# The modulation's scale in eight pieces by output channel, and the opening unit on x*scale with its rstd at eviction

## The chip, the cores and the metric

The kernel runs on one core of one Trainium2 chip, in one launch. The metric is the device time of the launch in microseconds, the median of the runs of a kernel.

## The reference

A transformer block with adaptive normalization (a first block over 256 tokens and 256 context tokens, D = 1024), followed by a second block with sparse attention. All arithmetic is float32. What matters here is the modulation and the first feed-forward:

```
mod_lat = (silu(c) @ w_mod + b_mod)            # 9 chunks of 1024: ml[0] shift, ml[1] scale, ml[2] gate, ...
mod_ctx = (silu(c_ctx) @ w_mod + b_mod)        # the same for the context tokens
x  = x  + 0.5 * ml[2] * swiglu(modulate(rms_norm(x,  norm1_g), ml[0], ml[1]), ffn1_w_in, ffn1_w_out)
cx = cx + 0.5 * mc[2] * swiglu(modulate(rms_norm(cx, norm1_g), mc[0], mc[1]), ffn1_w_in, ffn1_w_out)
modulate(h, shift, scale) = h * (1 + scale) + shift
swiglu(h, w_in, w_out): a, b = split(h @ w_in); (silu(a) * b) @ w_out
```

`w_mod` is 1024 x 9216 float32; one chunk of it (the scale, the shift) is 4 MiB.

## The kernel before

**Layout.** Features lie on the 128 partitions: `x` is [128, 8 chunks, 512], where columns 0 to 255 are the tokens and 256 to 511 the context tokens. Every instruction stream is written by hand, one per engine, with semaphores between them; each engine works strictly in the order of its stream.

**Units.** All large products are made of "units": one unit has 1 MiB of weights (1024 inputs x 256 outputs, loaded to `raw` by one DMA of the SyncE queue). ScalarE rounds it to `w_hi` (L524, in two halves), VectorE makes `w_lo = raw - w_hi` (L991, in two halves), and TensorE multiplies with three products per tile: w_hi*x_hi, w_hi*x_lo, w_lo*x_hi (L1799 to L1801). For 512 columns a unit has 8 chunks (`kc`) of six 512-column products. `w_hi`, `w_lo` and `raw` have two buffers, so unit k + 2 is prepared while unit k + 1 is multiplied. The two outputs of a unit lie in two banks of `ps_u` and are read at "eviction"; `drained` counts evictions, and unit k + 2 waits for that of unit k. Units 0 to 7 are the first eight of `ffn1`, each with a pair of tiles a, b of the swiglu.

**Modulation.** A chunk of `w_mod` comes as four "quarters" of 1 MiB (`mods`, slots `mod_slots` in `wide_scr` and `scr`), a quarter being 256 inputs x all 1024 outputs. For the first two chunks, the scale and then the shift, TensorE multiplies each quarter with silu(c), silu(c_ctx) by eight 256-column products (`mod`, L1764) into one bank; after the fourth, VectorE turns the bank (`modulation`, L1033) and adds the bias. The other seven chunks ride in later units: VectorE multiplies and adds them (`mod_products`, L1021 and L1024).

**The opening.** SyncE loads x (two DMAs), three quarters of the scale, unit 0's weights, the fourth quarter, the four quarters of the shift as slots come free, unit 1's weights. ScalarE squares x, GpSimd adds the squares of chunks 0 to 5 (L454), TensorE sums them over partitions (`stat_rows`, L1730), ScalarE and VectorE make rstd from it, TensorE spreads rstd over partitions (`spread`, L1747). Between these TensorE multiplies matrices of ones (`keep_busy_front`, L1863). Once the whole scale is there, VectorE makes `sq = x * scale * rstd` chunk by chunk (L1064), ScalarE `x_hi` from it (L614), VectorE `x_lo` (L1070), and unit 0 multiplies without the shift. The four shift quarters are multiplied inside unit 0, ahead of its chunks 1 to 4. What the shift adds to unit 0's outputs is a bias for each output: TensorE multiplies shift and unit 0's weights (`times_shift`, L1895, ahead of chunk 6), sums the parts inside unit 1 (L1903), and the bias enters at unit 0's eviction (`first_bias`, L636 and L1203). Unit 1 and all later ones take the shifted x: `x_hi` (L563) and `x_lo` (L1077) from `sq` and the shift.

**Afterwards** each unit of `ffn1` costs TensorE eight chunks, and VectorE two splits, the pair's product, and the products of one riding quarter.

## Time and profile before

| | before |
|---|---|
| median of 3 runs | 1256.49 us |
| lowest, highest | 1254.65, 1256.58 us |
| profiled execution, its own time | 1256.76 us |
| profiled execution, span | 1255.0 us |
| mean granted clock of TensorE | 0.996 of full speed |
| TensorE busy | 1239.7 us (99%) |
| VectorE busy | 888.6 us (71%) |
| ScalarE busy | 574.9 us (46%) |

The span is the stretch between the first and the last instruction in the trace; the own time of the execution has 1.8 us around it. Busy times of engines overlap. A granted clock of 1.00 is 2.4 GHz, 0.50 is 1.2 GHz.

### The profile page before, as it was taken

The numbers are of one execution on the slowest core, as the hardware profiler recorded it, in microseconds if no ns is written. First come the engines' busy times: TensorE is split into PE (matmuls) and PEld (weight loads), VectorE is DVE, ScalarE is ACT, GpSimd is POOL, SyncE is SP. The second block draws the span as 40 slices with busy tenths as digits, with TensorE's granted clock in tenths as the row PEclk, the third lists the DMA queues.
The fourth block names the chain that finished last, engine by engine and source line by source line (L and its number), as shares of the span: only waits on it lengthen the run. The fifth ranks groups of instructions, "written<-read, shape, count | busy, mean of one in ns | idle before, by whom it ended". The sixth has DMA issues, their size and how long they took to land.

```text
span 1255.0 us, 20607 instructions
## 1 busy us (share of the span) xinstructions
PE 1239.7 (99%) x7778; PEld 1093.1 (87%) x7778; DVE 888.6 (71%) x1395; ACT 574.9 (46%) x880; POOL 55.0 (4%) x65
## 2 busy tenths in 40 slices
PE   8999999999999999999999999999999999999998
PEld 7788888888888799988999888889999999888887
DVE  3887777777754765777666676767769977666765
ACT  3632123221234446554444654556475566554553
POOL 2000000000002000100001000000011301000001
PEclk8999999999999999999999999999999999999999
DMA  9565544455413234422445465544633334455542
GB/s 388 227 237 201 201 184 167 186 201 201 160 62 115 75 144 150 168 101 102 168 167 199 146 245 181 199 174 166 233 135 115 121 131 172 168 187 202 181 168 101
DMA packets 31826, 214.22 MB, mean 171 GB/s; under 512 B 3472, under 2 KB 4752, under 8 KB 7056
## 3 DMA queue, kind: packets, MB, share of 16 engines
q1 hardware_dynamic: 31184, 211.83, 46.0%
q10 hardware_dynamic: 576, 1.48, 0.3%
q8 instruction: 46, 0.75, 0.2%
q14 instruction: 20, 0.16, 0.0%
HBM read 212.24 MB, written 1.05 MB: 170 GB/s over the span
## 4 chain that ended last, share of the span: by engine, by line
PE 95%; DVE 2%; DMA 1%; issue 1%; ACT 0%; SPq 0%; DVEq 0%
PE ps_u L1801 28%; PE ps_u L1799 20%; PE ps_u L1800 19%; PE ps_u L1796 18%; PE ps_a L1718 1%; DMA scr<-in_mods 1%; PE ps_a L2001 1%; PE ps_a L1986 1%; PE ps_a L1764 1%; PE ps_a L1775 1%; PE ps_a L2190 1%; PE ps_a L1753 0%; PE ps_a L1730 0%; PE ps_a L1747 0%; DVE w_lo L991 0%
## 5 line engine op out<-in xcount | busy, mean ns | idle before, releaser
L524 ACT ACTIVATE w_hi<-raw 128x1024 fp32r<-128x1024 f32 x322 | 338.9, 1056 | 313.8 <-PE ps_u L1801 216.0
L991 DVE TENSOR_TENSOR w_lo<-raw,w_hi 128x1024 fp32r<-128x1024 f32 x322 | 393.4, 1223 | 121.0 <-ACT w_hi L524 120.5
L1801 PE MATMUL ps_u<-x_hi,w_lo 128*128 128x256 f32 (+1 forms) x1488 | 460.7, 310 | 0.0
L1799 PE MATMUL ps_u<-x_hi,w_hi 128*128 128x256 f32 (+1 forms) x1136 | 370.7, 326 | 2.5 <-DVE x_lo L1077 1.3
L1800 PE MATMUL ps_u<-x_lo,w_hi 128*128 128x256 f32 (+1 forms) x1072 | 344.2, 321 | 0.0
L1801 PEld LDWEIGHTS ps_u<-x_hi,w_lo 128*128 128x128 f32 x1488 | 282.6, 190 | 15.3
L1801 PE MATMUL ps_u<-h_hi,w_lo 128*128 128x256 f32 (+1 forms) x800 | 244.2, 305 | 0.0
L1799 PEld LDWEIGHTS ps_u<-x_hi,w_hi 128*128 128x128 f32 x1136 | 216.0, 190 | 25.9 <-issue 8.4
L1800 PEld LDWEIGHTS ps_u<-x_lo,w_hi 128*128 128x128 f32 x1072 | 203.9, 190 | 15.3 <-issue 0.5
L1801 PEld LDWEIGHTS ps_u<-h_hi,w_lo 128*128 128x128 f32 x800 | 151.6, 190 | 7.0
L1799 PE MATMUL ps_u<-h_hi,w_hi 128*128 128x256 f32 (+1 forms) x432 | 141.7, 328 | 0.4 <-DVE h_hi L1218 0.4
L1796 PE MATMUL ps_u<-h_hi,w_hi 128*128 128x512 f32 x368 | 129.5, 396 | 0.0
L1796 PE MATMUL ps_u<-x_hi,w_hi 128*128 128x512 f32 x352 | 122.7, 392 | 0.4 <-DVE x_hi L1077 0.4
L1800 PE MATMUL ps_u<-h_lo,w_hi 128*128 128x256 f32 (+1 forms) x368 | 122.9, 334 | 0.0
L1796 PE MATMUL ps_u<-x_lo,w_hi 128*128 128x512 f32 x256 | 90.8, 399 | 0.0
L1799 PEld LDWEIGHTS ps_u<-h_hi,w_hi 128*128 128x128 f32 x432 | 82.1, 190 | 8.4 <-issue 0.8
L1796 PEld LDWEIGHTS ps_u<-h_hi,w_hi 128*128 128x128 f32 x368 | 69.0, 188 | 16.5
L1796 PEld LDWEIGHTS ps_u<-x_hi,w_hi 128*128 128x128 f32 x352 | 65.8, 187 | 15.8 <-issue 1.0
L1800 PEld LDWEIGHTS ps_u<-h_lo,w_hi 128*128 128x128 f32 x368 | 69.9, 190 | 6.9
L1801 PE MATMUL ps_u<-x_lo,w_lo 128*128 128x256 f32 x256 | 71.8, 280 | 0.0
L1024 DVE SCALAR_TENSOR_TENSOR sq<-scr,sc_pad,sq 128x1024 f32<-128x1024 f32 x56 | 68.1, 1279 | 0.0
L1124 DVE TENSOR_TENSOR s<-ps_u,s 128x512 f32<-128x512 f32 x38 | 26.3, 692 | 49.2 <-ACT s L622 48.8
(293 smaller groups left out, 1216.0 us busy)
## 6 DMA issues: line engine op xcount, KB each, us to landing
raw<-in_stream SPq DMA_DIRECT2D x153, 1024.0 KB, 4.8
wide_scr<-in_mods SPq DMA_DIRECT2D x18, 1024.0 KB, 6.9
scr<-in_mods SPq DMA_DIRECT2D x18, 1024.0 KB, 6.9
raw<-in_stream SPq DMA_DIRECT2D x8, 768.0 KB, 4.0
x<-in_tokens SPq DMA_DIRECT2D x2, 1024.0 KB, 6.5
wide_scr<-in_cmp_w SPq DMA_DIRECT2D x8, 256.0 KB, 5.1
sq<-in_cmp_w SPq DMA_DIRECT2D x2, 1024.0 KB, 7.3
out<-x SPq DMA_DIRECT2D x4, 256.0 KB, 2.2
```

Of the source, the lines that this page charges most:

```text
L524: act.activation(w_hi[:, k % 2, cols], raw[:, k % 2, cols], ACT.Copy).then_inc(h_ready, 1)
L991: dve.tensor_tensor(w_lo[:, k % 2, cols], raw[:, k % 2, cols], w_hi[:, k % 2, cols].bitcast(F32), ALU.subtract).then_inc(l_ready, 1)
L1024: ins = dve.scalar_tensor_tensor(total_v, w[:, kc, :], by, total_v, ALU.mult, ALU.add)
L1124: dve.tensor_tensor(both, ps_u[:, b:b + 2, 0:S], both, ALU.add).then_inc(halves_summed, 1)
L1718: return pe.transpose(dst, src, ident[0:n, 0:n])
L1764: ins = pe.matmul(ps_a[rows, b, 0:MOD_COLS], sc_pad[:, 2 * quarter + kc, :], mod_slots[slot][:, lo:lo + MOD_COLS], start=(quarter == 0 and ...
L1775: ins = pe.matmul(ps_a[rows, MOD_BANKS[c], 0:MOD_COLS], one_col[:, v, :], mod_sums[:, c % 2, v, g * MOD_COLS:(g + 1) * MOD_COLS], start=(v ...
L1796: pe.matmul(ps_u[:, 2 * b + t, :], wh, both, start=(kc == 0), stop=False)
L1799: pe.matmul(dst, wh, xh, start=(kc == 0), stop=False)
L1800: pe.matmul(dst, wh, xl, start=False, stop=False)
L1801: ins = pe.matmul(dst, wl, xh, start=False, stop=(kc == span - 1))
L1986: ins = pe.matmul(ps_a[:, qt, :], q_cur[:, j, qt * P:(qt + 1) * P], k_all[:, g, :], start=True, stop=True)
```

## The change

The scale's weights are laid out by output channel: piece j of 0.5 MiB has all 1024 inputs of the 128 outputs of chunk j. Its products (`scale_piece`, eight of 128 columns) give chunk j of the scale alone; VectorE copies them (`piece_copy`), TensorE sums the four groups (`piece_sum`), VectorE makes (1 + scale) * gain for the chunk (`piece_scale`). Unit 0 takes `x * scale` without rstd (`first_hi`, `first_lo`), so that chunk j starts when piece j is through, and its two outputs are multiplied by rstd at eviction. The sums for rstd (now with GpSimd adding all eight chunks) and the spread of rstd move into unit 0, ahead of chunks 2 and 4; three of the shift quarters move to its chunks 5 to 7, the fourth and `times_shift` behind it. `x * scale * rstd` is made for unit 1 only, three chunks ahead of the shift and five between unit 1's `x_lo`. The DMA queue has the vectors, the identity, x, piece 0, half of unit 0's weights, pieces 1 to 3, the other half, pieces 4 to 7, the shift quarters and unit 1.

The core of the diff:

```diff
+            piece_load(0)
+            first_half(0, half_landed)
+            for j in range(1, 4):
+                piece_load(j)
+            first_half(1, raw_landed[0])
+            for j in range(4, KD):
+                piece_load(j)
             for u in range(4, MOD_FRONT):
-                sp.wait_ge(mod_done, u - 3)
+                sp.wait_ge(piece_done, 2 * (u - 3))
                 mod_load(u, u - 4)
             load(0, 1, KD)
...
@@ ScalarE @@
                 for kc in range(KD):
                     if i == 0:
                         act.wait_ge(halves_done, 5 + kc // 4)
+                        if kc in (2, 4):
+                            split(0, 1, kc // 2 - 1)
                     act.wait_ge(z_ready, 8 * i + kc + 1)
...
+            split(0, 0, 0)
+            first_hi(0)
             act.wait_ge(ident_landed, 16)
             prepare_root()
+            for kc in range(1, 4):
+                first_hi(kc)
+            split(0, 0, 1)
+            for kc in range(4, 6):
+                first_hi(kc)
             roots(0, 4)
-            splits(0, 0)
-            for kc in range(KD):
-                act.wait_ge(z_ready, kc + 1)
-                act.activation(x_hi[:, kc, :], sq[:, kc, :], ACT.Copy).then_inc(scaled_hi, 1)
-            splits(0, 1)
-            act.wait_ge(mods_ready, 2)
+            for kc in range(6, KD):
+                first_hi(kc)
+            act.wait_ge(mods_ready, 1)
             norm_hi(0, NB, 0)
...
@@ VectorE @@
+            def first_lo(kc):
+                dve.wait_ge(scaled_hi, kc + 1)
+                for s, cols in segs(NB):
+                    ins = dve.scalar_tensor_tensor(x_lo[:, kc, cols], x[:, kc, cols], am[:, 0, kc, s:s + 1],
+                                                   x_hi[:, kc, cols].bitcast(F32), ALU.mult, ALU.subtract)
+                ins.then_inc(scaled_lo, 1)
...
+            piece_copy(0)
+            piece_scale(0)
+            piece_copy(1)
             split(0, 0, 0)
...
+            for kc in range(KD):
+                first_lo(kc)
+                if kc + 1 < KD:
+                    piece_scale(kc + 1)
+                if kc + 2 < KD:
+                    piece_copy(kc + 2)
+                if kc == 2:
+                    split(0, 0, 1)
+                if kc == 4:
+                    spread(0, 4)
+            dve.wait_ge(rb_done, 1)
+            dve.tensor_copy(r_first, ps_a[:, 2, :]).then_inc(r_first_ready, 1)
+            dve.wait_ge(r_first_ready, 1)
+            for kc in range(3):
+                first_z(kc)
+            modulation(0, 0, 1)
+            dve.tensor_copy(shift_pad[:, :, 0:2], mods[:, 0:KD, :]).then_inc(shift_ready, 1)
+            for kc in range(KD):
+                shifted_lo(kc)
+                if kc + 3 < KD:
+                    first_z(kc + 3)
+                if kc == 0:
+                    split(0, 1, 0)
+                if kc == 2:
+                    split(0, 1, 1)
+                if kc == 1:
+                    dve.wait_ge(shift_rows, 1)
+                    dve.tensor_copy(shift_parts, ps_a[:, 3, 0:S]).then_inc(shift_copied, 1)
+            done(0, 0)
+            dve.tensor_tensor(s1[:, 0, :], bank(0, 0, NB), r_first, ALU.mult).then_inc(first_scaled, 1)
+            dve.tensor_tensor(t1[:, 0, :], bank(0, 1, NB), r_first, ALU.mult).then_inc(first_scaled, 1)
+            dve.wait_ge(first_scaled, 2)
+            dve.drain().then_inc(drained, 1)
...
@@ TensorE @@
                             if k + o == 0:
                                 unit(0, base, from_x(n), n, ready=scaled)
+                                front_mod(MOD_FRONT - 1)
+                                keep_busy_front(4)
+                                times_shift(0)
...
+            scale_piece(0)
+            keep_busy_front(1)
+            piece_sum(0)
+            scale_piece(1)
+            keep_busy_front(1)
+            piece_sum(1)
+            scale_piece(2)
+            keep_busy_front(3)
 
             def scaled(kc):
-                if 1 <= kc <= MOD_QUARTERS:
-                    front_mod(MOD_QUARTERS + kc - 1)
+                if kc + 3 < KD:
+                    scale_piece(kc + 3)
+                if kc + 2 < KD:
+                    piece_sum(kc + 2)
+                if kc == 2:
+                    stat_rows(0, 4, (0,), 0, 0)
+                if kc == 4:
+                    spread(0, 4)
+                if kc >= 5:
+                    front_mod(MOD_QUARTERS + kc - 5)
                 pe.wait_ge(scaled_lo, kc + 1)
-                if kc == 6:
-                    times_shift(0)
```

What TensorE has in its order around chunk 2 of unit 0. `wide_scr` and `scr` are the slots of the modulation's weights, `sc_pad` is silu(c), `ps_a` the banks for small products. Before (a shift quarter, L1764, then the six products of a chunk):

```order
L1764 MATMUL ps_a<-wide_scr,sc_pad 32x256 x8
L1799 MATMUL ps_u<-x_hi,w_hi 128x512
L1800 MATMUL ps_u<-x_lo,w_hi 128x512
L1801 MATMUL ps_u<-x_hi,w_lo 128x512
L1799 MATMUL ps_u<-x_hi,w_hi 128x512
L1800 MATMUL ps_u<-x_lo,w_hi 128x512
L1801 MATMUL ps_u<-x_hi,w_lo 128x512
```

Now (a scale piece, L1961, a piece's sum, L1971, the sums for rstd, L1806, then the chunk):

```order
L1961 MATMUL ps_a<-scr,sc_pad 32x128 x8
L1971 MATMUL ps_u<-one_of_group,turned 128x2
L1806 MATMUL ps_a<-ones,sq 128x1 x4
L1875 MATMUL ps_u<-x_hi,w_hi 128x512
L1876 MATMUL ps_u<-x_lo,w_hi 128x512
L1877 MATMUL ps_u<-x_hi,w_lo 128x512
L1875 MATMUL ps_u<-x_hi,w_hi 128x512
L1876 MATMUL ps_u<-x_lo,w_hi 128x512
L1877 MATMUL ps_u<-x_hi,w_lo 128x512
```

The quarter has moved behind (ahead of chunks 5 to 7 and after 7), and the scale's products and the rstd sums, which stood ahead of unit 0, have come in between its chunks.

What VectorE has from the turning of the shift (L1033, now L1072) to the end of unit 1's x_lo. Before:

```order
L1033 STREAM_TRANSPOSE turned<-ps_a 128x256
L1036 TENSOR_TENSOR mods<-turned,vec 128x16
L1182 COPY q_cur<-mods 128x8x2
L991 TENSOR_TENSOR w_lo<-raw,w_hi 128x1024 x2
L1077 SCALAR_TENSOR_TENSOR x_lo<-sq,mods,x_hi 128x256 x8
L1097 COPY q_cur<-ps_a 128x256
L1077 SCALAR_TENSOR_TENSOR x_lo<-sq,mods,x_hi 128x256 x8
```

Now, the first rows of it (`s` is rstd, copied to SBUF):

```order
L1072 STREAM_TRANSPOSE turned<-ps_a 128x256
L1075 TENSOR_TENSOR mods<-turned,vec 128x16
L1244 COPY q_cur<-mods 128x8x2
L1220 SCALAR_TENSOR_TENSOR x_lo<-sq,mods,x_hi 128x256 x2
L1213 SCALAR_TENSOR_TENSOR sq<-x,am,s 128x256 x2
L1029 TENSOR_TENSOR w_lo<-raw,w_hi 128x1024
L1220 SCALAR_TENSOR_TENSOR x_lo<-sq,mods,x_hi 128x256 x2
L1213 SCALAR_TENSOR_TENSOR sq<-x,am,s 128x256 x2
L1255 COPY q_cur<-ps_a 128x256
L1220 SCALAR_TENSOR_TENSOR x_lo<-sq,mods,x_hi 128x256 x2
L1213 SCALAR_TENSOR_TENSOR sq<-x,am,s 128x256 x2
L1029 TENSOR_TENSOR w_lo<-raw,w_hi 128x1024
```

The z of chunks 3 to 7 (L1213) and unit 1's splits (L1029) now stand between the x_lo; before, all z were done ahead of the shift.

## Rows read from the trace of the kernel before

**Rows 1.** The page: the chain that ended last, shares by engine.

```profile
PE 95%; DVE 2%; DMA 1%; issue 1%; ACT 0%; SPq 0%; DVEq 0%
```

**Rows 2.** Stretch 60 to 378 us: PE, PEld, DVE, ACT, POOL; clock, DMA share, GB/s.

```profile
60.00:378.00 318.00, 318.00 (x1478) 258.34 (x1477) 238.06 (x261) 84.50 (x99) 0.00 (x0) 1.00 0.48 182
```

**Rows 3.** Timeline and chain: unit 0's start, last shift quarter, unit 1's end.

```profile
27.64 0.47 PE L1799 MATMUL ps_u<-x_hi,w_hi 128*128 128x512 f32 x1 [1.18 <-DVE x_lo L1070]
...
36.96 1.07 PE L1764 MATMUL ps_a<-scr,sc_pad 128*32 128x256 f32 x16
...
56.16 0.23 PE ps_u L1801
```

**Rows 4.** Timeline: waits for landed weights; SyncE's issues.

```profile
11.44 1.07 PE L1764 MATMUL ps_a<-wide_scr,sc_pad 128*32 128x256 f32 x16 [0.76 <-DMA wide_scr<-in_mods]
17.58 1.93 PE L1764 MATMUL ps_a<-scr,sc_pad 128*32 128x256 f32 x16 [1.21 <-DMA scr<-in_mods]
20.04 2.00 ACT L524 ACTIVATE w_hi<-raw 128x1024 fp32r<-128x1024 f32 x2 [3.37 <-DMA raw<-in_stream]
24.70 17.70 SPq L378 DMA_DIRECT2D raw<-in_stream  x2
```

**Rows 5.** Half-microsecond stretches, columns as in Rows 2.

```profile
16.00:16.50 0.50, 0.37 (x4) 0.28 (x3) 0.00 (x0) 0.10 (x1) 0.00 (x0) 0.95 1.22 492
16.50:17.00 0.50, 0.00 (x0) 0.00 (x0) 0.18 (x1) 0.17 (x1) 0.00 (x0) 0.50 0.85 360
...
23.50:24.00 0.50, 0.50 (x16) 0.18 (x8) 0.00 (x0) 0.00 (x0) 0.00 (x0) 1.00 1.02 426
...
33.00:33.50 0.50, 0.50 (x3) 0.42 (x3) 0.50 (x3) 0.00 (x0) 0.00 (x0) 1.00 0.05 16
```

**Rows 6.** Timeline of VectorE and ScalarE; groups by form (busy, mean ns).

```profile
38.81 3.29 ACT L563 ACTIVATE x_hi<-sq,mods 128x256 fp32r<-128x256 f32 x8
41.15 3.25 DVE L1077 SCALAR_TENSOR_TENSOR x_lo<-sq,mods,x_hi 128x256 fp32r<-128x256 f32 x8
44.31 0.42 DVE L1097 COPY q_cur<-ps_a 128x256 f32<-128x256 f32 x1
60.12 0.68 DVE L1207 TENSOR_TENSOR t<-s,ps_u 128x512 f32<-128x512 f32 x1
...
L991 DVE TENSOR_TENSOR w_lo<-raw,w_hi 128x1024 fp32r<-128x1024 f32 x7 | 8.5, 1222 | 4.6 <-ACT w_hi L524 4.6
L1064 DVE SCALAR_TENSOR_TENSOR sq<-x,am,ps_a 128x256 f32<-128x256 f32 x16 | 6.9, 476 | 0.0
L1077 DVE SCALAR_TENSOR_TENSOR x_lo<-sq,mods,x_hi 128x256 fp32r<-128x256 f32 x16 | 6.5, 480 | 1.3 <-ACT x_hi L563 1.3
```

**Rows 7.** The chain in unit 0: a quarter, a first product, the next; bias sum.

```profile
29.27 1.00 PE ps_a L1764 x16
30.27 0.43 PE ps_u L1799
30.70 0.23 PE ps_u L1800
...
47.73 0.34 PE ps_a L1903 x4
```

**Rows 8.** Timeline of TensorE ahead of unit 0.

```profile
1.04 9.64 PE L1863 MATMUL ps_u<-ones 128*128 128x128 f32 x62 [1.04 <-DVE ones L972]
15.31 1.05 PE L1730 MATMUL ps_a<-ones,sq 128*128 128x1 f32 x8
19.44 2.08 PE L1747 MATMUL ps_a<-cst,rstd 128*128 128x128 f32 x8
24.19 2.27 PE L1863 MATMUL ps_u<-ones 128*128 128x128 f32 x18
```

**Rows 9.** GpSimd's additions; VectorE's L1173, durations ns min/median/max.

```profile
7.73 6.94 POOL L454 TENSOR_TENSOR sq<-sq 128x512 f32<-128x512 f32 x5 [7.30 <-ACT sq L545]
...
L1173 DVE TENSOR_TENSOR one_of_group<-one_of_group,cst x2: 163/666/1169, 9.3 to 10.5; 128x2 f32<-128x2 f32 x2
```

More of the change, by code:

```diff
@@ L259, in program @@
         xl_ready = sem("x_lo_ready")
+        half_landed = sem("first_unit_half_landed")
+        odd_landed = [sem(f"odd_piece_landed{i}") for i in range(4)]
+        piece_done = sem("scale_piece_multiplied")
+        piece_copied = sem("scale_piece_copied")
+        piece_summed = sem("scale_piece_summed")
+        r_first_ready = sem("first_rstd_copied")
+        first_scaled = sem("first_unit_times_rstd")
         scaled_hi = sem("unshifted_x_hi_ready")
@@ L447, in sums @@
             def sums(n, width):
-                made = n if n < 3 else n - 1
-                for kc in range(1, SUMMED):
+                made = sum(ADDED[0:n]) - n
+                for kc in range(1, ADDED[n]):
                     pool.wait_ge(sq_ready, KD * n + kc + 1)
                     if kc > 1:
-                        pool.wait_ge(sq_sums, (SUMMED - 1) * made + kc - 1)
+                        pool.wait_ge(sq_sums, made + kc - 1)
                     pool.tensor_tensor(sq[:, 0, 0:width], sq[:, 0, 0:width], sq[:, kc, 0:width], ALU.add).then_inc(sq_sums, 1)
@@ L1054, in spread, with norm_lo @@
                 dve.reciprocal(rstd[:, 0:tiles], root[:, 0:tiles]).then_inc(recip_done, 1)
-            def norm_lo(n, i, width, scale, shift, at=0, between=None, beside=False):
+            def norm_lo(n, i, width, scale, shift, at=0, beside=False):
                 dve.wait_ge(rb_done, n + 1)
@@ L1066, in z @@
                     ins.then_inc(z_ready, 1)
-                def scaled(kc):
-                    dve.wait_ge(scaled_hi, kc + 1)
-                    dve.tensor_tensor(x_lo[:, kc, :], sq[:, kc, :], x_hi[:, kc, :].bitcast(F32), ALU.subtract).then_inc(scaled_lo, 1)
                 def lo(kc):
@@ L1084, in norm_lo @@
                         z(kc + 1)
-                    if between is None:
-                        lo(kc)
-                    else:
-                        scaled(kc)
-                        if kc == 2:
-                            split(0, 0, 1)
-                if between is not None:
-                    between()
-                    for kc in range(KD):
-                        lo(kc)
-                        if kc == 3:
-                            dve.wait_ge(shift_rows, 1)
-                            dve.tensor_copy(shift_parts, ps_a[:, 3, 0:S]).then_inc(shift_copied, 1)
+                    lo(kc)
             def modulated(i, scale):
@@ L1166, in out_parts @@
                     split(0, k + 2, 1)
[L1168 removed]
+            dve.wait_ge(vec_ready, 2)
             dve.wait_ge(ident_landed, 16)
[L1170 to L1174 removed]
@@ new lines, in first_z, with shifted_lo @@
+            def first_z(kc):
+                for s, cols in segs(NB):
+                    ins = dve.scalar_tensor_tensor(sq[:, kc, cols], x[:, kc, cols], am[:, 0, kc, s:s + 1], r_first[:, cols],
+                                                   ALU.mult, ALU.mult)
+                ins.then_inc(z_ready, 1)
+            def shifted_lo(kc):
+                dve.wait_ge(xh_ready, kc + 1)
+                for s, cols in segs(NB):
+                    ins = dve.scalar_tensor_tensor(x_lo[:, kc, cols], sq[:, kc, cols], mods[:, kc, s:s + 1],
+                                                   x_hi[:, kc, cols].bitcast(F32), ALU.add, ALU.subtract)
+                ins.then_inc(xl_ready, 1)
@@ L1720, in stat_rows @@
             def stat_rows(n, tiles, rows, first, last):
-                made = n if n < 3 else n - 1
                 for kc in rows:
                     if kc == 0:
-                        pe.wait_ge(sq_sums, (SUMMED - 1) * (made + 1))
+                        pe.wait_ge(sq_sums, sum(ADDED[0:n + 1]) - (n + 1))
                     else:
@@ L1862, in keep_busy_front @@
                 for _ in range(n):
-                    pe.matmul(ps_u[:, 3, 0:P], ones[:], ones[:], start=True, stop=True)
+                    pe.matmul(ps_a[:, 3, 0:P], ones[:], ones[:], start=True, stop=True)
             pe.drain().then_inc(halves_done, 4)
             pe.wait_ge(ones_ready, 1)
-            keep_busy_front(31)
+            keep_busy_front(24)
             pe.wait_ge(ones_ready, 6)
```

116 lines of the change are left out of this document (69 added, 47 removed).

## The prediction, on record before the kernel ran

> **What bounds the kernel now.** I read the page first: TensorE holds 95% of the chain that ended last [rows 1]. From 60 to 378 us its busy time equals the stretch and the clock is 1.00 [rows 2], so what reaches 60 us early or late should reach the end so. The change lies in the opening, so the question is when unit 2, the first in the steady run, starts.
>
> The timeline of the opening has three anchors [rows 3]. Unit 0's first product starts at 27.64. The last of the four shift quarters, riding in unit 0, ends at 38.03 (36.96 + 1.07). Unit 1's last product starts at 56.16 and lasts 0.23, so unit 2 starts at 56.39: 18.36 us after the last shift quarter. Ahead of 27.64 the engine waits for weights: the first quarter of the scale lands at about 11.4, the third at 17.53, unit 0's weights at 20.0 [rows 4]. The stretches of half a microsecond show the clock at 0.95 from 16.0, at 0.50 from 16.5, and back at 1.00 by 23.5; the queues move about 420 GB/s and are empty from 33 on [rows 5], until unit 2's weights are issued at 42.4 (24.70 + 17.70 [rows 4]). So before, unit 0 starts late, finds its data there, and the DMA queue has some 10 us of slack behind it.
>
> **What goes, and what it is worth at most.** The wait for the whole scale goes. Unit 0 can start when piece 0, its own first half and one trip through the engines are done. Half 0 stands behind the same 3 MiB as the first quarter did, so it lands near 11.5. Then ScalarE's split takes 1.0 and VectorE's 1.22 [rows 4, 6], then the first x_lo 0.81, then piece 1's scale, piece 2's copy and its sum, queued ahead of the first product, about 0.7. Sum 15.3: at best 12 us earlier than 27.64. That isn't the gain, since unit 0 then waits for what it didn't wait for.
>
> **Piece 4.** Chunk 1 has piece 4 in front of it. 5.5 MiB stand up to its end, between the third quarter (5 MiB, 17.53) and unit 0's weights (6 MiB, 20.0): about 18.8. From there TensorE has, in order: four scale pieces, five piece sums, seven chunks, the sums for rstd, the spread, four shift quarters. Prices, all at 2.4 GHz: a chunk is six products of 0.23, so 1.38; a quarter is 1.00 [rows 7]. A scale piece has the quarter's sixteen passes with half the columns, a form that the trace doesn't show. It is bounded by 0.5 (half of 1.00) and 1.00 (if loads of weights and issue set it, which stay the same); a quarter is nearest, and half of it is in columns that go, so I take 0.6, near the lower end. A piece sum is two passes over 128x128 weights: the bias sum's four passes cost 0.34 [rows 7], the row sums' eight 1.05 [rows 8]; so 0.17 to 0.26, I take 0.2. Row sums: eight passes, 1.05 [rows 8], which with half of the spread's 2.08 at the low clock makes 2.1. After each piece of other work a chunk starts 0.2 late (0.43 against 0.23 [rows 7]), eight times, 1.6. Sum: 4x0.6 + 5x0.2 + 7x1.38 + 2.1 + 4x1.0 + 1.6 = 20.8. The last shift quarter ends at 18.8 + 20.8 = 39.6, against 38.03. So even at full clock the early start is used up: unit 0 is spread over 24 us, because the pieces, their sums, the rstd work and all shift quarters now stand between its chunks, where before four quarters and the shift rows did.
>
> **From the last shift quarter to unit 2.** Before 18.36, set by TensorE's units 0 and 1. Now the chain is VectorE's, since x*scale*rstd (z) is made anew for five chunks between the x_lo of unit 1: turning the shift 0.8 (from 38.03 to 38.81); ScalarE's first two x_hi 1.65 and its split 1.0; VectorE's split 1.2; then seven x_lo and four z at 0.81 (two instructions 0.40 apart), 9.0, with the copy 0.42 and the other split 1.2; then the two multiplications by rstd 1.4 (0.68 each), small work 0.3, the split for unit 2 1.2 [rows 6]; about 0.2 for handovers, an estimate. Sum 18.4. TensorE needs 11.4 for unit 1, inside it. So this stretch is as long as before, by coincidence, and the kernel moves by what the last shift quarter moves. The bias edits of unit 0 sit on slack: the two multiplications replace a PSUM read of the same width, and ScalarE's silu waits for them off this chain.
>
> z now reads rstd from SBUF. The rows show 476 ns with a PSUM operand and 480 without [rows 6], so I count no gain. The Trainium skill ("VectorE: DVE Perf Modes", section on the TRN2 errata) gives 58 + N cycles for a source in SBUF and 120 + N for one in PSUM; by that the four z of the chain would save about 0.5 us, an estimate from that page, and the rows disagree with it.
>
> **The clock.** Before, the warm-up ends at 10.68 (1.04 + 9.64 [rows 8]); TensorE is then at work for all but 0.8 of the next 5.7 us, on quarters and one-column sums, and the clock still falls at 16.4 (0.95 and 0.50 in adjacent slices [rows 5]). Now the warm-up is 24 matmuls of ones, not 31; nine of them took 2.27 later [rows 8], so seven fewer end it near 9.0. Up to 16 us follow three pieces, two sums and five such matmuls, 3.5 us of work in 7. I therefore expect half clock from about 13. It came back 5.7 us after work resumed at 17.58 [rows 4, 5]. Now work is steady from about 16, so 20 to 23. In half clock piece 2, three matmuls of ones, piece 3 and a sum (2.2 at full) take about 4.4: chunk 0 starts at 18.5 to 19.5 and ends near 21.7, past piece 4's landing. Then 20.8 at full clock: 42.5, which is 4.5 late. If the clock is back at 20 it is 3.2 late; I take 3.8.
>
> The Trainium skill ("TensorE: Matmul & The Clock Gate", part 1) says that idleness throttles the array and sustained activity releases it. The stretch from 10.7 to 16.4 shows more: an engine busy by its records, on one-column products, was throttled too.
>
> **What costs nothing.** The last shift quarter's load now waits for piece 7's product (about 28 to 31; before, it was issued by 24.7 [rows 4]), and unit 1's weights queue behind it on SyncE. Two MiB take 5 us and some 2 to land, so 35 to 38; they are needed at 41 and 45. Without that cover each us would count. GpSimd adds seven tiles, not five, at 1.39 each (6.94 for five [rows 9]): done at 17.5, first needed in front of chunk 2, after 21.
>
> **The sum.** Own time of the profiled execution 1256.76 (span 1255.0), +3.8 = 1260.6; the median of the runs is 0.27 lower, so 1260.3. A measurement can tell 0.2%, 2.5 us.
>
> **Rivals.**
> *Clock stays up* (2.4 GHz throughout): 39.6 against 38.03, +1.5, 1258.0. For it: matmuls of ones between pieces. Against it: before, more work didn't hold it. 22%.
> *VectorE held by GpSimd.* While GpSimd added, a 128x2 two-source operation took 1.169 us and its twin 0.163 [rows 9]. Now the split, two x_lo and the adds themselves meet up to 17.5. If each of two or three is held 1.0, chunk 0 is 1 to 2 later in half clock still: +5 to +6, 1262. 17%.
> *The overhead vanishes* (faster). If pieces, sums, rstd work and restarts, 7.1 of the 20.8, fit beside chunks, TensorE has 13.7 after 18.8 and the shift's landing near 34 ends last: 4 us earlier than 38.03, 1252.5. The sign turns when 1.6 of the 7.1 hides at full clock, and 0.2% is passed when 4.1 does. Against it: one engine in order; before, a quarter cost a chunk 1.20 in full [rows 7]. 6%.
> *Nothing moves* (pieces bring what the new work takes, within 1 us of 1256.5): clock at full and pieces landing 1.2 us sooner, since halves of a MiB have less in flight. 8%.
> *The main case*, half clock until 20 to 23: 47%, from 1258.7 to 1261.7.
>
> **How the numbers follow.** The predicted time is the main case's, 1260.3. The range goes from 1257.0, inside the case of full clock, to 1262.8, inside the held VectorE's; the main case's own range is 1258.7 to 1261.7. Slower by over 0.2% means above 1259.0: most of the main case and the held one, 0.61. Same: full clock, nothing moves, the low edge of the main one, 0.33. Faster: 0.06.
>
> **What would show it.** In the profile after: the first product of unit 0 at 16 to 20, before 27.64; the granted clock at 0.50 somewhere from 13 to 23; the last shift quarter's end at 41 to 43; 18 us from there to unit 2; in unit 1 TensorE idle before products, released by VectorE's x_lo. The prediction is wrong if the last shift quarter ends before 39, or if unit 1 isn't paced by VectorE, so that unit 2 starts less than 17 us behind it.

## The result: slower by 0.8%, and the profile after

| | before | after |
|---|---|---|
| median (lowest to highest), 6 runs each | 1256.53 us (1254.65 to 1256.97) | 1266.24 us (1264.00 to 1268.61) |
| ratio to before | 1 | 1.0079, 95% interval 1.0063 to 1.0095 |
| profiled execution, own time; span | 1256.76; 1255.0 us | 1266.99; 1265.2 us |

The forecast was 1260.3 us, with a range from 1257.0 to 1262.8. The kernel came out 5.9 us above the forecast and outside the range: on the right side, by far too little.

The page first. TensorE's share of the chain, 95% before [rows 1], is now 91%, and VectorE has 5%:

```profile
PE 91%; DVE 5%; issue 1%; ACT 1%; DMA 1%; SPq 0%; ACTq 0%; DVEq 0%
```

The stretches say where. This is the stretch of [rows 2] (columns as there), then four of one microsecond behind 97 us:

```profile
60.00:378.00 318.00, 314.30 (x1453) 254.28 (x1452) 241.67 (x264) 84.82 (x101) 0.00 (x0) 0.99 0.48 184
...
97.00:98.00 1.00, 0.38 (x4) 0.20 (x8) 1.00 (x2) 0.00 (x0) 0.00 (x0) 0.62 0.99 418
98.00:99.00 1.00, 1.00 (x16) 0.40 (x8) 1.00 (x2) 0.00 (x0) 0.00 (x0) 0.50 0.98 418
99.00:100.00 1.00, 1.00 (x9) 0.50 (x2) 0.30 (x1) 0.57 (x2) 0.00 (x0) 0.50 0.38 156
100.00:101.00 1.00, 1.00 (x4) 0.78 (x3) 0.69 (x1) 1.00 (x2) 0.00 (x0) 0.67 0.00 0
```

Before, TensorE was busy for all of the 318 us. Now 3.7 us are missing, and about 3.4 us pass at half clock, 3.0 of them behind the gap. This is the stretch on which the prediction had let everything rest.

The timeline of TensorE, the rows that answer to [rows 3], then the two waits behind 60 us:

```profile
20.33 0.78 PE L1875 MATMUL ps_u<-x_hi,w_hi 128*128 128x512 f32 x1
...
41.92 1.07 PE L1840 MATMUL ps_a<-scr,sc_pad 128*32 128x256 f32 x16
...
47.83 0.47 PE L1875 MATMUL ps_u<-x_hi,w_hi 128*128 128x512 f32 x1 [2.75 <-DVE w_lo L1029]
...
53.21 0.50 PE L1875 MATMUL ps_u<-x_hi,w_hi 128*128 128x512 f32 x1 [1.03 <-DVE x_lo L1220]
...
60.72 0.47 PE L1875 MATMUL ps_u<-x_hi,w_hi 128*128 128x512 f32 x1
...
72.38 0.50 PE L1875 MATMUL ps_u<-x_hi,w_hi 128*128 128x512 f32 x1 [0.51 <-DVE h_lo L1284]
...
97.62 1.94 PE L1851 MATMUL ps_a<-sq,one_col 128*32 128x256 f32 x16 [3.19 <-DVE sq L1063]
```

Unit 0 starts 7.3 us earlier, its last shift quarter ends at 42.99 instead of 38.03, and unit 2 starts at 60.72. The prediction has 56.39 for that start before, which is the end of unit 1's last product in the chain. The timeline, from which the 60.72 is taken, has unit 2's first product at 56.22. So, like for like, unit 2 is 4.5 us late, where 3.8 was forecast, and the other 5.7 of the 10.2 us between the two spans come behind it.

The last row is `mod_sum(0)`, the sum over partitions of the first riding chunk, which TensorE has behind unit 4. It waits for VectorE, which makes the four quarters' products. Before, then after, follow VectorE's first riding product (L1021 and L1060 are the same instruction), the rows up to the sum, and a later wait of 1.25 us that both kernels have:

```profile
55.27 1.41 DVE L1021 TENSOR_SCALAR sq<-wide_scr,sc_pad 128x1024 f32<-128x1024 f32 x2
...
56.22 0.39 PE L1799 MATMUL ps_u<-x_hi,w_hi 128*128 128x512 f32 x1
...
88.95 1.07 PE L1775 MATMUL ps_a<-sq,one_col 128*32 128x256 f32 x16
...
411.24 0.47 PE L1799 MATMUL ps_u<-x_hi,w_hi 128*128 128x512 f32 x1 [1.25 <-DVE x_lo L1077]
```

```profile
65.40 1.41 DVE L1060 TENSOR_SCALAR sq<-wide_scr,sc_pad 128x1024 f32<-128x1024 f32 x2
...
92.70 4.87 DVE L1063 SCALAR_TENSOR_TENSOR sq<-scr,sc_pad,sq 128x1024 f32<-128x1024 f32 x4
97.49 1.22 DVE L1029 TENSOR_TENSOR w_lo<-raw,w_hi 128x1024 fp32r<-128x1024 f32 x1
...
421.27 0.47 PE L1875 MATMUL ps_u<-x_hi,w_hi 128*128 128x512 f32 x1 [1.25 <-DVE x_lo L1112]
```

VectorE comes out of the opening 10.1 us late (65.40 against 55.27), TensorE only 4.5. From VectorE's first riding product to the sum it takes 32.2 us (97.62 - 65.40). Before, the sum stood 33.7 us behind that product, so VectorE was done 1.5 us ahead of it and nobody waited. Now 10.1 - 1.5 = 8.6, and the sum is 8.67 us later than before. The 1.25 us wait ends 10.03 us later, so the half clock behind the gap costs 1.4, about half of its 3.0 us. The last 0.2 of the 10.2 us between the spans come later.

### The profile page after: what moved, and what is told of

It reads as the page before. It is cut to its first block, busy times and chain, and to the rows that moved or that the text cites. A ratio compares the mean times of both kernels' runs of the same rounds, so it can differ in the third digit from the quotient of the medians.

```text
span 1265.2 us, 20743 instructions
## 1 busy us (share of the span) xinstructions
PE 1241.5 (98%) x7820; PEld 1091.6 (86%) x7820; DVE 895.6 (71%) x1418; ACT 576.6 (46%) x888; POOL 57.5 (5%) x67
## 4 chain that ended last, share of the span: by engine, by line
PE 91%; DVE 5%; issue 1%; ACT 1%; DMA 1%; SPq 0%; ACTq 0%; DVEq 0%
PE ps_u L1877 27%; PE ps_u L1875 18%; PE ps_u L1872 18%; PE ps_u L1876 18%; PE ps_a L1795 1%; PE ps_a L2107 1%; PE ps_a L2092 1%; DVE sq L1063 1%; DVE w_lo L1029 1%; DMA wide_scr<-in_mods 1%; PE ps_a L1851 1%; PE ps_a L1806 1%; PE ps_a L2296 0%; PE ps_a L1829 0%; DVE x_lo L1220 0%
## 5 line engine op out<-in xcount | busy, mean ns | idle before, releaser
L1029 DVE TENSOR_TENSOR w_lo<-raw,w_hi 128x1024 fp32r<-128x1024 f32 x322 | 394.3, 1226 | 120.9 <-ACT w_hi L549 120.1
L480 POOL TENSOR_TENSOR sq<-sq 128x256 f32<-128x256 f32 (+1 forms) x27 | 31.8, 1178 | 735.6 <-ACT sq L601 668.9
```

The source lines that it names most:

```text
L480: pool.tensor_tensor(sq[:, 0, 0:width], sq[:, 0, 0:width], sq[:, kc, 0:width], ALU.add).then_inc(sq_sums, 1)
L1029: dve.tensor_tensor(w_lo[:, k % 2, cols], raw[:, k % 2, cols], w_hi[:, k % 2, cols].bitcast(F32), ALU.subtract).then_inc(l_ready, 1)
```

## The experiments

Theory A: the end is set by VectorE at the first riding sum, 32.2 us behind its first riding product. The rivals: the end is set by what TensorE brings to unit 2, or by the clock, or by GpSimd's hold on VectorE. Executions of one kernel differ by 3 to 8 us, so a median is read with its interval, and a step of under 1 us from the trace. "Ratio" is to the kernel before measured beside each, whose medians were 1256.5 to 1257.8. The starts of units 1 and 2 are their first products in the timeline; some records are missing there, so they are good to 0.2 us. What each edit brought, from its profiled execution (us; "sum" is the start of the riding sum, in brackets TensorE's wait in front of it):

| kernel | median | ratio (95%) | first product | last shift quarter ends | unit 1, unit 2 | first riding product | sum |
|---|---|---|---|---|---|---|---|
| before | 1256.5 | | 27.64 | 38.03 | 44.8, 56.2 | 55.27 | 88.95 (0) |
| after | 1266.2 | 1.0079 (1.0063 to 1.0095) | 20.33 | 42.99 | 47.8, 60.7 | 65.40 | 97.62 (3.2) |
| 1 sum later | 1262.1 | 1.0052 (1.0036 to 1.0069) | 20.28 | 42.41 | 47.3, 60.3 | 64.82 | 104.66 (0) |
| 2 more ones | 1267.9 | 1.0093 (1.0074 to 1.0113) | 19.59 | 42.15 | 47.0, 59.9 | 64.55 | 96.77 (3.2) |
| 3 before, VectorE late | 1261.2 | 1.0033 (1.0020 to 1.0045) | 26.81 | 37.20 | 44.0, 55.4 | 58.99 | 91.21 (3.0) |
| 4 one addition | 1268.5 | 1.0094 (1.0078 to 1.0109) | 20.63 | 42.46 | 47.3, 60.3 | 64.86 | 97.09 (3.2) |
| 5 splits and z first | 1266.6 | 1.0066 (1.0044 to 1.0089) | 20.82 | 44.35 | 47.5, 59.2 | 63.44 | 95.66 (3.2) |
| 6 three edits | 1260.2 | 1.0028 (1.0014 to 1.0042) | 20.03 | 42.59 | 45.3, 57.0 | 61.27 | 101.16 (0) |
| 7 before, sum later | 1256.3 | 0.9997 (0.9979 to 1.0014) | 28.14 | 38.68 | 45.5, 56.8 | 55.88 | 100.44 (0) |
| 8 z first | 1263.6 | 1.0062 (1.0042 to 1.0082) | 20.69 | 43.07 | 47.9, 60.9 | 63.10 | 95.32 (1.6) |
| 9 shift earlier | 1258.5 | 1.0006 (0.9994 to 1.0018) | 19.74 | 38.87 | 43.7, 55.8 | 60.45 | 100.29 (0) |
| 10 chunk ahead of sums | 1262.8 | 1.0042 (1.0026 to 1.0059) | 19.84 | 40.46 | 46.7, 60.4 | 65.05 | 104.89 (0) |
| 11 one sum behind | 1259.1 | 1.0015 (1.0002 to 1.0028) | 19.04 | 39.49 | 44.3, 56.4 | 61.09 | 100.97 (0) |
| 12 and one addition | 1259.0 | 1.0006 (0.9996 to 1.0015) | 19.85 | 40.29 | 45.1, 57.2 | 61.85 | 101.70 (0) |

In the six rows in which TensorE waits at the sum (after, 2, 3, 4, 5, 8), it stands 32.2 us behind VectorE's first riding product each time, with unit 2 anywhere from 55.4 to 60.9. In row 3 this is the kernel before, with nothing changed but VectorE's load.

**1. The sum one unit later** (in the changed kernel).

```diff
-                            if behind == MOD_QUARTERS - 1 and 0 <= c < MOD_SUMMED // MOD_QUARTERS:
+                            if k + o == MOD_QUARTERS + 1:
+                                mod_sum(0)
+                            if behind == MOD_QUARTERS - 1 and 1 <= c < MOD_SUMMED // MOD_QUARTERS:
                                 mod_sum(c)
```

> The changed kernel, with TensorE's sum of the first riding chunk (which waits for VectorE's products of four quarters) behind unit 5 instead of behind unit 4. Theory A (VectorE comes out of the opening 10.1 us late, TensorE only 4.3; the 5.5 us between them are paid at this sum: 3.3 us of wait and 1.6 us of half clock after it): both go, so about 4.9 us faster than the changed kernel, 1261.3 us, 0.4% above the kernel before; no wait at the sum, clock 1.00 from 60 to 120 us. Rival B (the backlog is only handed on, to the next unit's split or eviction): less than 1 us faster, 1265 to 1266, and a new wait of some 3 us between 94 and 130 us. Rival C (the loss isn't at this sum): no change, 1266.2.

The wait is gone and the median is 4.1 us lower, 1262.1, where theory A had 1261.3. The two intervals still touch (1.0036 to 1.0069, and 1.0063 to 1.0095), and the trace is sharper: the later 1.25 us wait ends at 416.07 instead of 421.27, 5.2 us earlier, of which 0.6 is an opening that ran ahead and 4.6 the wait of 3.2 and the clock's 1.4. VectorE is late as before, and at the sum it costs nothing, since 11 us of products now stand in front of it. Of the 5.5 us that are left in the median the trace shows 4.8 at that wait (416.07 against 411.24): 4.1 from the opening, and 0.7 at units 3 and 4.

**3. The kernel before, with VectorE 4.6 us late.**

```diff
+                            if at + u == 0:
+                                for spare in (h_lo, h_hi):
+                                    for r in (4, 6):
+                                        dve.tensor_tensor(spare[:, r:r + 2, :], x[:, 0:2, :], x[:, 2:4, :], ALU.add)
```

> The kernel BEFORE with four additions of 128x1024 put into VectorE's order ahead of its first riding products (about 4.6 us of work; their results are overwritten unused). Theory A (VectorE had only 1.6 us to spare at the first riding sum, its last product ending at 87.45 and TensorE coming there at 89.02): TensorE waits 3.0 us there, and the clock falls behind it, some 1.5 us more: 1261.0 us; with the clock up 1259.5. Rival (VectorE is busy 71% and TensorE bounds the kernel, so VectorE's lateness is made up): 1256.5, same as before.

```profile
58.99 1.41 DVE L1021 TENSOR_SCALAR sq<-wide_scr,sc_pad 128x1024 f32<-128x1024 f32 x2
...
91.21 1.07 PE L1779 MATMUL ps_a<-sq,one_col 128*32 128x256 f32 x16 [3.01 <-DVE sq L1024]
```

The opening of this kernel is the old one, and some 4.6 us of work on VectorE alone make it 4.1 us slower (0.33% of 1256.6; 2.5 to 5.7). The wait is the 3.0 us forecast, and in the profile the clock falls behind it as in the changed kernel. In this trace the cost is 4.6 us: the 1.25 us wait ends at 415.03, 3.8 later than before, although the opening ran 0.8 ahead. An engine at 71% busy turned out to have 1.5 us to spare.

**7. The kernel before, sum one unit later**: the edit of 1 on the other kernel.

> The kernel before with the first riding sum one unit later, nothing else. Theory A: there VectorE's products ended 1.6 us ahead of the sum, so nothing waits, and moving it changes nothing: 1256.5, within 0.2%. Rival B (the later place is better in itself, for example since eviction and sum no longer fall together): it gains 1 us or more here too, and then part of the gain of the changed kernel with the later sum was not the wait.

Nothing moves, so the later place is no better in itself, and the gain of 1 was the wait with its clock fall.

**2. More ones-matmuls in front**: 30 instead of 24 for the warm-up, 8 more ahead of piece 1, 10 instead of 3 ahead of piece 3.

```diff
-            keep_busy_front(24)
+            keep_busy_front(30)
...
+            keep_busy_front(8)
...
-            keep_busy_front(3)
+            keep_busy_front(10)
```

> The changed kernel with 24 more matmuls of ones in the gaps ahead of unit 0 (30 instead of 24 in the warm-up, 8 behind the first piece's sum, 10 instead of 3 behind piece 2), so that the granted clock stays at 1.00. Theory of the prediction (half clock is worth 2.9 us, the distance between its cases of half and full clock): the last shift quarter ends near 40, 1263.3 us. Theory A (unit 0's start was set by the pieces' landing and by VectorE, which was held by GpSimd's additions; half clock cost only chunk 0 its second 1.0 us and some 0.4 ahead of it): the last shift quarter ends at 41.4 to 41.9, 1264.7 to 1265.2 us. In both the wait at the first riding sum stays.

Two stretches of this kernel, then the spread of rstd in it and in the changed kernel:

```profile
12.00:20.00 8.00, 7.62 (x94) 6.47 (x94) 4.91 (x7) 4.21 (x7) 6.05 (x5) 1.00 1.02 397
20.00:24.00 4.00, 4.00 (x46) 2.69 (x44) 2.54 (x8) 1.72 (x5) 0.00 (x0) 1.00 1.04 430
...
30.73 1.16 PE L1823 MATMUL ps_a<-cst,rstd 128*128 128x128 f32 x8 [0.39 <-DVE rstd L1093]
```

```profile
31.57 1.14 PE L1823 MATMUL ps_a<-cst,rstd 128*128 128x128 f32 x8
```

Full clock from 12 us on (after: 0.50 from 12.0 to 22.0), and yet the first product is only 0.74 and unit 2 only 0.85 us earlier. Both theories had expected more. TensorE multiplies piece 4 at 21.16 instead of 22.74, 1.6 us earlier, but at the spread of rstd 0.84 of that is left: 0.2 went at a piece's sum, and 0.5 right ahead of the spread, where TensorE waits for VectorE's rstd. The prediction had priced the half clock at 2.9 us (42.5 against 39.6). Bought with these ones, full clock is worth 0.85. The median is not lower; the intervals of this kernel and of the changed one overlap, so the 0.85 can't be seen in it.

**4. One of GpSimd's seven additions** (`ADDED[0]` 2 instead of 8).

> The changed kernel with one of GpSimd's seven additions of squares, so that GpSimd is done before VectorE's first split; the squares of six chunks are left out of rstd. Theory A (VectorE's two-source operations were held by GpSimd: the first split took 1.82 instead of 1.22 us, the first x_lo 1.88 instead of 0.88): both take their usual time, the first product starts at 18.6 to 18.9 instead of 20.33, the last shift quarter ends 1.4 to 1.7 earlier, 1264.6 us. Rival (the clock or the landings set unit 0's pace): VectorE is faster but the last shift quarter ends within 0.5 us of 42.99, 1266 us.

The squares of six chunks are missing from rstd in this kernel, so its output is not the reference's.

VectorE at the same place in the changed kernel, and in this one:

```profile
15.62 1.82 DVE L1029 TENSOR_TENSOR w_lo<-raw,w_hi 128x1024 fp32r<-128x1024 f32 x1
...
17.37 1.88 DVE L1207 SCALAR_TENSOR_TENSOR x_lo<-x,am,x_hi 128x256 fp32r<-128x256 f32 x2
```

```profile
16.24 1.22 DVE L1029 TENSOR_TENSOR w_lo<-raw,w_hi 128x1024 fp32r<-128x1024 f32 x1
17.37 0.87 DVE L1207 SCALAR_TENSOR_TENSOR x_lo<-x,am,x_hi 128x256 fp32r<-128x256 f32 x2
```

The hold is real, 1.6 us over the two, and theory A missed: the first product comes at 20.63, and the last shift quarter ends 0.5 us earlier. Piece 1 was multiplied 0.6 us later in this execution (14.88 against 14.27), so counted from there the first product gains 0.3. I read that as TensorE's own queue (ones, piece 3, a sum) standing ahead of that product; kernel 12 tests it.

**8. z ahead of the shift.** VectorE makes z of chunks 3 to 6 in its idle 3.56 us.

```diff
             for kc in range(3):
                 first_z(kc)
+            for kc in range(3, 7):
+                first_z(kc)
             modulation(0, 0, 1)
...
-                if kc + 3 < KD:
-                    first_z(kc + 3)
+                if kc == 4:
+                    first_z(7)
```

> The changed kernel with z of chunks 3 to 6 made ahead of the shift, in VectorE's idle 3.56 us, and nothing else moved (ScalarE still rounds unit 1's weights after the shift). Theory A (VectorE's work ahead of the riding products sets the end): unit 1 starts at 47 us as before or 0.8 earlier, VectorE ends the opening's x_lo 2.5 to 3.2 us earlier as long as ScalarE does not hold it, and the end comes 2 to 3 us earlier: median 1263.5 to 1264.3. Rival B (ScalarE's rounding after the shift holds both): VectorE gains under 1 us, and the median stays at 1265.5 to 1266.3.

```profile
63.10 1.41 DVE L1060 TENSOR_SCALAR sq<-wide_scr,sc_pad 128x1024 f32<-128x1024 f32 x2
...
95.32 1.07 PE L1853 MATMUL ps_a<-sq,one_col 128*32 128x256 f32 x16 [1.56 <-DVE sq L1063]
```

This is the clearest trace: unit 1 and unit 2 start no earlier than in the changed kernel (47.9, 60.9), VectorE is 2.3 us earlier, and the sum follows VectorE by 2.3 us. The median is 2.6 us lower (1263.6), as theory A had it, but its interval overlaps that of the changed kernel (1.0042 to 1.0082, and 1.0063 to 1.0095). In the two profiled executions the difference is some 3.5 us: besides the 2.3, the clock didn't fall behind the shorter wait (1.4), and two late stretches, +3.1 and -2.9, nearly cancel (last section).

**5. Splits and z ahead of the shift.** ScalarE's `splits(0, 1)` stand ahead of its wait for the shift; VectorE makes w_lo's first half and z of chunks 3 to 5 there.

```diff
+            splits(0, 1)
             act.wait_ge(mods_ready, 1)
             norm_hi(0, NB, 0)
...
+            split(0, 1, 0)
+            for kc in range(3, 6):
+                first_z(kc)
             modulation(0, 0, 1)
```

> The changed kernel with work put into the gap ahead of the shift: ScalarE rounds both halves of unit 1's weights before it waits for the shift, VectorE makes w_lo of the first half and z of chunks 3 to 5 there (before: after it), the rest as before. Theory A (two engines come out of the opening late; the end is set by VectorE at the first riding sum): the shift quarter still ends near 43.0 us, unit 1 starts near 45.5 instead of 47.83 us and runs without the 1.0 us wait, unit 2 starts near 57.5 instead of 60.7 us; VectorE ends the opening's x_lo near 55.0 instead of 57.8 us. TensorE gains 3.2 us but VectorE only 2.8, so the wait at the riding sum stays (3.3 to 4 us) and the end comes 2.8 us earlier: profiled span 1262.4, median 1263.4. Rival B (the end is set by when TensorE reaches unit 2 alone, and the wait at the sum is a cost of its own that does not move with VectorE): 3.2 us earlier with the same wait, or, if the wait at the sum were due to the transfers of the riding quarters, TensorE's 3.2 us are lost in it and the time stays at 1266.2.

The median missed: 1266.6, with an interval from 1262.5 to 1268.2. The trace shows the gain up to the sum: unit 1 starts 3.1 us behind the last shift quarter (after: 4.8), VectorE rides 2.0 us earlier though this execution's front ran 1.4 us late, and the sum comes 2.0 us earlier, again 32.2 behind. Then 1169.6 us follow from the end of the sum, where the other five kernels that wait have 1163.9 to 1166.7. The edit touches nothing there, and 3.1 of the 3.9 us on top lie between 703 and 877 us, in a stretch that took 174.3 us in this execution and 171.1 in ten others (last section). So the step is seen in the trace and not in the median.

**6. All three**: 5, 1 and 2 together.

> The changed kernel with the three edits together: the gap ahead of the shift filled as in the kernel above, the first riding sum one unit later, and the ones-matmuls ahead of piece 1 and quarter-ones in front lengthened (30, 8, 10). Theory A: the gains add up, as each touches another term: 0.85 us in unit 0 (as the trace of the kernel with more ones showed), 3.2 us in unit 1, 4.5 us at the sum: unit 2 starts near 56.6 us, as early as in the kernel before (56.39), no wait at the sum, and the median is 1257.5 to 1258.5. Rival B: the times of TensorE's start at unit 2 do not carry to the end one for one, since later waits (eviction of unit 1, the second sum) take them back: 1260 to 1262.

Unit 2 starts at 57.0 and nothing waits at the sum, as theory A had it; the median is 1260.2, 1.7 us over its upper value and at the lower one of rival B. Kernel 7 has unit 2 at nearly the same time (56.8). Against it kernel 6 is 0.7 us later at every mark from the sum to 696 us, with no other wait than 0.2 us at unit 3; then come 3.1 us more in one late stretch and 2.5 less in another, and the profiled executions end 1.2 us apart (1258.8 against 1257.6). The medians are 3.9 us apart, and what of that the edits do stays open.

**9. The shift two chunks earlier**: kernel 6, with the four quarters two and two ahead of chunks 5 and 6, VectorE's z of chunks 3 to 7 back between the x_lo, and w_lo's first half behind the turn of the shift. The place of the quarters in the diff:

```diff
-                if kc >= 5:
-                    front_mod(MOD_QUARTERS + kc - 5)
+                if kc in (5, 6):
+                    front_mod(2 * kc - 6)
+                    front_mod(2 * kc - 5)
...
-                                front_mod(MOD_FRONT - 1)
```

> The kernel with all three edits, and the shift's four quarters multiplied two and two ahead of unit 0's chunks 5 and 6 (before: one each ahead of 5, 6, 7 and behind 7), so that VectorE turns the shift while TensorE still has two chunks of unit 0; VectorE's z of chunks 3 to 7 stands between the x_lo again. In the kernel with the three edits the last quarter ended at 42.6, unit 1 began at 45.3 and unit 2 at 57.0 us. Theory A (the shift's place behind unit 0's last chunk costs TensorE the turn of the shift and the first x_lo, as no product is left to hide it): last quarter ends near 39.2, unit 0 near 42.0, unit 1 begins near 43.1 and pauses up to 0.8 us for x_lo, unit 2 begins near 55.5; median 1258.7, 1.5 us under the three edits' 1260.2. Rival B: the quarters have not landed that early and TensorE waits for them as long as it gains: last quarter near 41 us, median 1260.2 or more.

Theory A: the last quarter ends at 38.87, unit 1 begins at 43.67 (0.6 later than expected, with a pause of 0.2), unit 2 at 55.76, and the median is 1258.5. The quarters had landed. This is the best form of the change among these kernels, and it is level with the kernel before (0.9994 to 1.0018), with a unit 2 that is 0.5 us earlier and an eviction wait of 0.5 at unit 3.

**10. Each sum behind a chunk**, and **11. only piece 2's**.

```diff
+                if 0 < kc and kc + 1 < KD:
+                    piece_sum(kc + 1)
                 if kc + 3 < KD:
                     scale_piece(kc + 3)
-                if kc + 2 < KD:
-                    piece_sum(kc + 2)
...
+                    pe.wait_ge(piece_copied, KD)
```

> The kernel above, and the sum over the groups of piece kc + 2 moved behind the products of chunk kc, so that unit 0's first chunk no longer waits for VectorE's copy of piece 2, which stands behind an x_lo that GpSimd's additions hold for 1.88 us. Theory A: the first product comes 0.65 us earlier (19.4 instead of 20.0 us), and as TensorE is busy without a gap from there to the shift, everything behind it and the end come 0.65 us earlier: median 1258.0. Rival B: the next x_hi comes too late then (VectorE and ScalarE take 2.0 us for a chunk, TensorE 2.4), TensorE waits at each chunk, and nothing is gained or up to 1 us lost.

```profile
28.19 0.50 PE L1873 MATMUL ps_u<-x_hi,w_hi 128*128 128x512 f32 x1 [0.56 <-DVE x_lo L1206]
...
31.73 1.16 PE L1821 MATMUL ps_a<-cst,rstd 128*128 128x128 f32 x8 [1.20 <-DVE rstd L1092]
...
34.97 1.93 PE L1838 MATMUL ps_a<-wide_scr,sc_pad 128*32 128x256 f32 x32 [0.57 <-DVE turned L1196]
...
38.65 0.28 DVE L1200 TENSOR_SCALAR am<-ps_u,scale_one,vec 128x2 f32<-128x2 f32 x1 [2.07 <-PE ps_u L1970]
...
43.80 0.44 DVE L1071 STREAM_TRANSPOSE turned<-ps_a 128x256 f32<-128x256 f32 x1
```

Rival B, and more of it: 4.3 us slower than 9. A sum made one chunk later makes VectorE's scale, ScalarE's x_hi and the x_lo later, and TensorE waits. The last quarter ends only 1.6 us later than in 9, but VectorE turns the shift 4.9 us later (43.80 against 38.94), since its last scale waits for the last sum and the first z stand behind it. Part of the 1.6 is not the sums' place: the kernel also has TensorE wait for VectorE's last copy ahead of the shift quarters (the last line of the diff), 0.57 us. For 11 the sum of piece 2 alone moved (`if kc == 1: piece_sum(2)`):

> The kernel with the shift two chunks earlier (1258.5, first product at 19.74, unit 2 at 55.76 us), with the sum over groups of piece 2 alone moved behind unit 0's first chunk, all other sums where they were. Theory A (TensorE is the bound from its first product on, and only the steady spacing of the later sums was wrong in the kernel where every sum was moved): first product near 19.1, unit 2 near 55.2, 0.6 us gained: median 1257.9. Rival B (VectorE and ScalarE set the pace of the early chunks, so the first product's time does not matter): the second chunk starts when it did, unit 2 stays at 55.8 and the median at 1258.5.

Neither theory: the first product comes 0.7 us earlier than in 9 and unit 2 0.65 later. The sum comes at 21.21 where VectorE wanted it at 21.0, and piece 3's sum then waits 0.57 for its copy:

```profile
21.63 0.28 DVE L1200 TENSOR_SCALAR am<-ps_u,scale_one,vec 128x2 f32<-128x2 f32 x1 [0.59 <-PE ps_u L1970]
...
22.16 0.38 PE L1970 MATMUL ps_u<-one_of_group,turned 128*128 128x2 f32 x2 [0.57 <-DVE turned L1196]
```

So even the start of unit 0 is not TensorE's alone: it is a ring through three engines.

**12. Kernel 11 with one addition on GpSimd.**

> The kernel above with one of GpSimd's seven additions left in the opening unit's rstd: the squares of six chunks are left out of the sum, so its output is not the reference's. It prices the hold that GpSimd's additions put on VectorE (w_lo 1.82 to 2.23 instead of 1.22, first x_lo 1.88 instead of 0.88 us). Theory A: VectorE reaches the first x_lo's end 1 to 2 us earlier, the first product is at 17.5 to 18.2 us (the ones-matmuls and piece 3 stand ahead of it), the later chunks follow, and the end comes 1 to 1.5 us earlier than in the kernel above: median 1256.5 to 1257. Rival B (TensorE's own queue ahead of the first product, ones-matmuls to 18.4 us and piece 3 behind its landing, sets it): first product no earlier than 18.8, under 0.3 us gained.

x_lo takes 0.88 and is done at 17.8, and the first product still starts at 19.85, 0.58 behind piece 3's products (19.27). In this execution piece 1 was multiplied 0.87 us later than in 11 (14.90 against 14.03), and from there to the first product it is 4.95 us here and 5.01 there. Rival B: GpSimd's hold is hidden. Where the sum of piece 2 stands ahead of the first product (2, 6, 9), what shows of it is at most 0.38 us: there this sum waits for a copy that stands behind the held x_lo.

## Why the prediction was wrong, point by point

- **Unit 0's start.** Said 18.5 to 19.5, was 20.33. Half clock from 12.0 to 22.0 us (said 13 to 20 or 23). ScalarE split half 0 at 12.40, where it was to land near 11.5, and a wait of 2.06 us for piece 1 was not in the sum.
- **The 20.8 us of work behind piece 4.** It ran without a gap from 22.74 to 42.99, 20.3 us: right. A piece is 0.57, a sum 0.24. It began 1.0 us later than said (21.7) and was 0.5 shorter, so that the last shift quarter ended at 42.99 (said 42.5): two misses that half cancel.
- **From there to unit 2.** Said 18.4, was 17.7, paced by VectorE, with 2.75 us of waiting in front of unit 1 and 1.03 inside it: right. Kernel 5 makes it 14.9 (44.35 to 59.2), with ScalarE and VectorE at work before the shift is known.
- **The size of the clock term** was wrong: 2.9 us said, 0.85 measured in 2, with the ones that buy it.
- **GpSimd's hold**, a rival at 17%, happened (1.82 and 1.88 us) and hardly counted (4, 12).
- **z from SBUF.** Its two instructions stay 0.40 us apart, so no gain, as the rows had said.
- **The failed step** is in the first paragraph: "From 60 to 378 us its busy time equals the stretch and the clock is 1.00 [rows 2], so what reaches 60 us early or late should reach the end so." So the sum has no term behind unit 2, and 5.7 us came there. The sentence holds for TensorE's own lateness. But the change had a second engine come out of the opening late, by 10.1 us: VectorE turns the shift 5.0 us later (43.06 against 38.10), needs 3.7 more from there to its last x_lo, with five z in between, and 1.5 more behind it, with the two multiplications by rstd. The prediction had walked that very chain, to the split for unit 2, and stopped there. It had the 18.4 us "as long as before, by coincidence" for TensorE, and did not ask when VectorE had been done before: 55.27, ahead of unit 2's start at 56.22, where now it is 65.40, 4.7 us behind that of 60.72. By [rows 2] VectorE is busy 238 of 318 us. As an average that is a quarter to spare; from its first riding product to the sum it needed 32.2 of 33.7 us. So the 5.6 us by which VectorE fell further behind than TensorE (10.1 against 4.5) met a margin of 1.5. Of the 4.1 that were left, 0.9 shows at units 3 and 4 and 3.2 at the sum, and the clock added 1.4. Kernel 3 makes this wait from the kernel before, 1 takes it away, 8 shortens it, and 7 shows that the sum's place alone gains nothing. The prediction's own signs, but for a first product 0.3 us outside its bounds, all came, since none of them looked behind unit 2.

Of the 9.7 us in the medians, 4.1 go with the sum (1) and 1.9 more with the splits, z and the ones (6), and 1.7 with the shift's place (9). The intervals of neighbours in this row touch or overlap, so single steps of it are not clear of the noise; the way from the changed kernel to 6 and that to 9 are. What is left, 2.0 to 1256.5 and 0.7 to the 1257.8 of the kernel before measured beside kernel 9, is within 0.2%. So the change's idea, an earlier start for unit 0, gives nothing here: the start is 7.9 us earlier in kernel 9 and unit 2 0.5 us earlier, since the scale's work fills unit 0 instead of the time ahead of it.

## What to carry to other kernels

Carry the lateness of each engine out of an edited stretch, not that of the busiest one alone, and hold each against its margin at the next place where the engines meet: the time from its start to the meeting, less its work on the way. A share of 71% says nothing of a margin; the two timelines up to the first wait do. And behind a wait of some 3 us on TensorE the clock may cost 1.4 to 1.5 us more.
